# A shared expert's down product summed inside the small-group stage of a two-block transformer kernel, with early loads and the last group's products reordered

## What was changed

The shared down product leaves the first pair of items. Its weights (1 MB) are loaded later, behind the items, into the buffer that held the items' rows; VectorE multiplies them by the block's gate, and eight 512-column matmuls of the program (2 token tiles, 2 halves, 2 parts of the contraction), add the product to the four PSUM banks in which the groups are summed, just ahead of the last group. `shared` is then no longer filled by ScalarE; VectorE's first addition into it becomes a plain scaling. The lanes of the first group are asked for right behind pair 0, and one of its two further pieces ahead of pair 1. The last steps of the shared gate/up product are closed ahead of the first row selection. In the last group both halves of the down product come ahead of both sums. With one weight job fewer, the eight stores that fill `y_dram` are asked for one job earlier each.

```diff
--- before.py
+++ after.py
@@ -195,7 +195,6 @@
     for t in range(2):
         two += [(f"xT5.{2 * t}", A), (f"xT5.{2 * t + 1}", V), (f"route2.{t}", V)]
     two += [("rank2", V), ("shgu.0", V), ("start2", V), ("items2", V), ("shgu.1", V), ("tokens2", V), ("shT", A)]
-    two += [(f"shdown.{n}.{t}", A) for n in range(2) for t in range(2)]
     return [one, two]
 
 
@@ -214,14 +213,14 @@
     two += y_jobs(4, 5) + [("pna", "w_proj_na_2", 0, 1024, 4)]
     two += y_jobs(6, 7) + [("pmla", "w_proj_mla_2", 0, 1024, 4)]
     two += [("wout2.0", "w_out_2", 0, 512, 8), ("wout2.1", "w_out_2", 512, 512, 8),
-            ("route2", "w_router_2", 0, E2, 8), ("shgu", "w_sh_up_2", 0, 2 * FF, 8),
-            ("shdown", "w_sh_down_2", 0, D, 2)]
+            ("route2", "w_router_2", 0, E2, 8), ("shgu", "w_sh_up_2", 0, 2 * FF, 8)]
     return [one, two]
 
 
 Y_CHUNKS = [(NQ0, 512), (NK0, 512), (NV0, 512), (QL0, 416), (GN0, 512), (GN0 + 512, 512),
             (GM0, 512), (GM0 + 512, 512)]
 Z_CHUNKS = [(QI0, 512), (KI0, 72), (Q0, 512), (K0, 512), (V0, 512), (U0, 512)]
+SHARED_DOWN = ("shdown", "w_sh_down_2", 0, D, 2)
 SLOTS = 3
 BANKS = (7, 8)
 
@@ -358,6 +357,7 @@
         part_list = rw1.rearrange("p k n -> p (k n)")[:, 0:4 * (WHOLE + 2)].rearrange("p (g i) -> p g i", g=4).bitcast(U32)
         shared_hidT = kTf[:, 1024:1536].rearrange("p (t f s) -> p t f s", t=2, f=2)
         ysq = yTf[:, 1024:2048].rearrange("p (h n) -> p h n", h=2)
+        shared_w = qT.rearrange("p a s -> p (a s)")
         silq, hidq = PTf[:, 1536:1792], PTf[:, 1792:2048]
         quad_same = yTf[:, 1280:1280 + 4 * E1].rearrange("p (t k e) -> p t k e", t=2, k=2)
         second_half = [kmT_vm[:].rearrange("p a s -> p (a s)"), tmp.rearrange("p t d -> p (t d)"), quad_w[:, 1, 2, :], quad_w[:, 1, 3, :]]
@@ -515,7 +515,7 @@
                 sp.wait_ge(E("moe2_experts_listed"), 1)
                 pairs = pair_count(sp)
 
-                def load_pair(i, again, between=None):
+                def load_pair(i, again=False):
                     experts = []
                     for s in range(2):
                         k = i * 2 + s
@@ -530,8 +530,6 @@
                         experts.append(sp.value_load(item_expert[0:1, bass.ds(k, 1)], min_val=0, max_val=E2 - 1))
                         sp.dma_start(item_gate_up(s).rearrange("p k n -> p (k n)"), A["w2_pack"][bass.ds(experts[s], 1), :, 0:4096].rearrange("o p n -> p (o n)"))\
                             .then_inc(E(f"moe2_gate_up_loaded{s}"), 16)
-                    if between is not None:
-                        between()
                     for s in range(2):
                         if again:
 
@@ -545,7 +543,7 @@
 
                 def load_first_lanes():
 
-                    sp.wait_ge(E("bank_filled"), last_use("shdown"))
+                    sp.wait_ge(E("bank_filled"), last_use("shgu"))
                     sp.wait_ge(E("moe2_experts_listed"), 1)
                     for j in range(4):
                         e = sp.value_load(item_base[0:1, j:j + 1], min_val=0, max_val=E2 - 1)
@@ -554,14 +552,19 @@
 
                             load_down(2, j, e)
 
-                load_pair(0, False)
-                load_pair(1, True, load_first_lanes)
-                sp.wait_ge(E("bank_filled"), group_at["tokens2"][2])
-                sp.wait_ge(E("xn_parts_stored"), 16)
-                sp.wait_ge(E("moe2_experts_listed"), 1)
-                for j in range(2):
+                def load_first_halves(j):
+
+                    sp.wait_ge(E("moe2_experts_listed"), 1)
                     e = sp.value_load(item_base[0:1, j:j + 1], min_val=0, max_val=E2 - 1)
                     load_first_half(j, first_half[j], e)
+
+                load_pair(0)
+                load_first_lanes()
+                sp.wait_ge(E("xn_parts_stored"), 16)
+                load_first_halves(0)
+                load_pair(1, True)
+                sp.wait_ge(E("bank_filled"), group_at["tokens2"][2])
+                load_first_halves(1)
                 with sp.Fori(2, pairs) as i:
                     load_pair(i, True)
                 return pairs
@@ -663,6 +666,8 @@
                     load_first_half(j, quad_w[:, 1, j, :], first[j])
                 lane_after("moe2_down_made", pairs * 2, 2, 0, first)
                 lane_after("moe2_down_made", pairs * 2 + 1, 2, 1, first)
+                sp.wait_ge(E("moe2_rows_copied"), pairs * 2 + 1)
+                sp.dma_start(shared_w, A["pack_shdown"]).then_inc(E("shared_down_loaded"), 16)
 
                 def load_quad(i, experts, lanes):
                     for g, freed in enumerate(("moe2_quad_gate_up_half", "moe2_quad_gate_up_made")):
@@ -728,7 +733,7 @@
             sp.wait_ge(E("xn_parted"), 2)
             sp.dma_start(xn_parts_dram.rearrange("(t p a) n -> p t a n", p=P, a=4), xn_parts.rearrange("p t a k w -> p t a (k w)")).then_inc(E("xn_parts_stored"), 16)
 
-            assert loaded_value("shgu")[0] == 0 and loaded_value("shdown")[0] == 1 and loaded_value("route2")[0] == 2
+            assert loaded_value("shgu")[0] == 0 and loaded_value("route2")[0] == 2
             sp.wait_ge(E("bank_filled"), last_use("route2"))
             pairs = items()
             small_quads(pairs)
@@ -1007,6 +1012,16 @@
             def quads(n, pairs):
 
                 lane = [slice(SLAB * j, SLAB * (j + 1)) for j in range(4)]
+
+                def shared_down():
+
+                    pe.wait_ge(E("shared_down_gated"), 1)
+                    for t in range(2):
+                        for half in range(2):
+                            for f in range(2):
+                                c0 = 1024 * f + 512 * half
+                                nc.tensor.matmul(bank[:, 4 + 2 * t + half, :], shared_hidT[:, t, f, :], shared_w[:, c0:c0 + 512],
+                                                 start=False, stop=False, skip_group_check=True)
 
                 def quad(i, first, last=None):
 
@@ -1056,10 +1071,8 @@
                         tr = nc.tensor.transpose(bank[:, 3, S + t * P:S + (t + 1) * P], sel_gated[:, t, :], ident[:])
                     tr.then_inc(E(f"moe{n}_quad_hidden_turned"), 1)
                     pe.wait_ge(E(f"moe{n}_quad_hidden_copied"), i)
-                    for half in (1, 0):
-                        if half == 0 and last is None:
-
-                            pe.wait_ge(E(f"moe{n}_quad_rows_copied"), i + 1)
+                    def down(half):
+
                         if last is not None:
                             pe.wait_ge(E(f"moe{n}_last_loaded{4 + half}"), 64)
                         else:
@@ -1070,6 +1083,9 @@
                                 mm = nc.tensor.matmul(bank[lane[j], 2 + half, :], hidqT[:, f, lane[j]],
                                                       quad_w[:, 2, j, c0:c0 + 512], start=(f == 0), stop=(f == 1))
                         mm.then_inc(E((f"moe{n}_quad_down_made", f"moe{n}_quad_down_half")[half]), 1)
+
+                    def combined(half):
+
                         if half == 1:
                             pe.wait_ge(E(f"moe{n}_quad_half_copied"), i)
                         else:
@@ -1078,6 +1094,17 @@
                             mm = nc.tensor.matmul(bank[:, 4 + 2 * t + half, :], mix[:, t * P:(t + 1) * P], ysq[:, half, :],
                                                   start=first, stop=False, skip_group_check=True)
                             mm.then_inc(E(f"moe{n}_combined"), 1)
+
+                    down(1)
+                    if last is None:
+                        combined(1)
+
+                        pe.wait_ge(E(f"moe{n}_quad_rows_copied"), i + 1)
+                        down(0)
+                    else:
+                        down(0)
+                        combined(1)
+                    combined(0)
 
                 if n == 2:
 
@@ -1090,6 +1117,8 @@
                 quads_n = quad_count(pe, n)
                 with pe.Fori(3 if n == 1 else 2, quads_n) as i:
                     quad(i, False)
+                if n == 2:
+                    shared_down()
                 quad(quads_n, False, last_quad(pe, n))
 
             def items():
@@ -1117,9 +1146,6 @@
                             mm = nc.tensor.matmul(bank[:, s, :], xT[:, s, k, :], item_gate_up(s)[:, k, :], start=(k == 0), stop=(k == KD - 1))
                         mm.then_inc(E("moe2_gate_up_made"), 1)
 
-                    if first:
-                        pe.wait_ge(E("moe2_hidden_copied"), 1)
-                        shared_down()
                     for s in range(2):
                         pe.wait_ge(E("moe2_hidden_copied"), i * 2 + s + 1)
                         pe.wait_ge(E(f"moe2_down_loaded{s}"), i * 16 + 16)
@@ -1404,14 +1430,6 @@
                 pe.wait_ge(E("shared_hidden_ready"), 2)
                 turn("shT", [hid[:, t, f * P:(f + 1) * P] for t in range(2) for f in range(2)])
 
-            def shared_down():
-
-                copied(pe, "shT")
-                for n in range(2):
```

(28 more changed lines are left out.)

## What the kernel has to compute

```python
def moe_ffn(h, w_router, e_bias, w_eg, w_eu, w_ed, w_sg, w_su, w_sd):
    scores = jax.nn.sigmoid((t @ w_router).astype(jnp.float32))
    ...
    _, eidx = lax.top_k(sel, TOP_K)          # 8 of 64 experts for each token
    ...
    def expert_chunk(args):
        xc, gch = args
        hg = jnp.einsum('cd,edf->cef', xc, w_eg)
        hu = jnp.einsum('cd,edf->cef', xc, w_eu)
        a = jax.nn.silu(hg) * hu * gch[..., None]
        return jnp.einsum('cef,efd->cd', a, w_ed)
    routed = lax.map(expert_chunk, (tc, gc)).reshape(T, D)
    shared = (jax.nn.silu(t @ w_sg) * (t @ w_su)) @ w_sd
    return (routed + shared).reshape(B, S, D)
...
        y_ffn = moe_ffn(h2, ...)
    x = x + gate2 * y_ffn
```

## The kernel as it stood

| what | value |
|---|---|
| time, median of 3 runs | 1162.08 us (1161.39 to 1163.03) |
| the profiled execution's own time | 1158.34 us |
| its span in the profile | 1156.5 us |
| TensorE busy | 1000.9 us, 87% |
| VectorE busy | 451.5 us, 39% |
| ScalarE busy | 215.5 us, 19% |
| GpSimd busy | 158.5 us, 14% |
| DMA, mean rate | 326 GB/s, 376.74 MB |
| mean granted TensorE clock | 0.947 of full speed |

### One profiled run, no edit

One profiled execution on the slowest core, in us unless ns is written; L12 is line 12 of the kernel. 1 busy time (PEld: TensorE's weight loads), 2 busy tenths in 40 slices (PEclk: granted clock), 3 DMA queues, 4 the chain that ended last, 5 costly groups with the idle time before them and its releaser, 6 DMA issues. The chain is left out here.

```text
span 1156.5 us, 12289 instructions
## 1 busy us (share of the span) xinstructions
PE 1000.9 (87%) x4201; PEld 479.4 (41%) x4201; DVE 451.5 (39%) x1018; ACT 215.5 (19%) x460; POOL 158.5 (14%) x209
## 2 busy tenths in 40 slices
PE   7999997897887777599999998889999999984766
PEld 3545543445332222145555545454444444341221
DVE  1796272235121110134825024646244244244315
ACT  2204301321111111211643212011211112100000
POOL 0000011100000000000000000034545545121010
PEclk9999999898998888899999998899999999998879
DMA  9552488989799999961589959759999999999997
GB/s 326 211 202 89 171 320 304 374 350 387 314 410 422 422 422 419 420 158 58 206 307 347 349 241 347 308 199 418 403 378 355 383 352 352 350 418 420 420 417 281
DMA packets 71811, 376.74 MB, mean 326 GB/s; under 512 B 20047, under 2 KB 22347, under 8 KB 41883
## 3 DMA queue, kind: packets, MB, share of 16 engines
q1 hardware_dynamic: 58347, 328.54, 72.5%
q0 software_dynamic: 13424, 47.69, 10.6%
HBM read 338.66 MB, written 48.14 MB: 334 GB/s over the span
## 5 line engine op out<-in xcount | busy, mean ns | idle before, releaser
L878 PE MATMUL bank<-wring,hT 128*128 128x512 f32 (+3 forms) x608 | 249.8, 570 | 7.7 <-DVEq L1724 3.8
L878 PEld LDWEIGHTS bank<-wring,hT 128*128 128x128 f32 x608 | 113.0, 198 | 132.4 <-issue 122.0
L1117 PE MATMUL bank<-wring,qT 128*128 128x512 f32 x352 | 155.1, 593 | 2.5 <-DMA wring<-in_w_pack 2.4
L1041 PE MATMUL bank<-wring,kT 128*32 128x512 f32 x768 | 103.2, 667 | 48.8 <-DMA wring<-in_w_pack 46.1
L1117 PEld LDWEIGHTS bank<-wring,qT 128*128 128x128 f32 x352 | 65.8, 190 | 81.1 <-issue 76.7
L789 POOL DMA_INDIRECT PRT<-xn_parts_dram,part_now x88 | 89.7, 1019 | 39.0 <-issue 23.6
L1133 PE MATMUL bank<-wring,PRT 128*128 128x512 f32 x176 | 79.3, 593 | 0.7 <-ACT hT L1446 0.7
L1070 PE MATMUL bank<-wring,yT 128*32 128x512 f32 x416 | 56.9, 670 | 24.3 <-DMA wring<-in_w_pack 18.0
L1041 PEld LDWEIGHTS bank<-wring,kT 128*32 128x32 f32 x768 | 26.0, 120 | 117.9 <-DMA wring<-in_w_pack 60.7
L1003 PE MATMUL bank<-kT,x 128*128 128x128 f32 x480 | 64.0, 298 | 8.6 <-DVEq L1724 8.2
L878 PE MATMUL bank<-wring,yT 128*128 128x512 f32 x160 | 70.2, 595 | 0.7 <-ACT yT L1446 0.7
(11 more groups left out here) (371 smaller groups left out, 1038.9 us busy)
## 6 DMA issues: line engine op xcount, KB each, us to landing
wring<-in_w_pack SPq DMA_DIRECT2D x154, 1024.0 KB, 15.9
wring<-in_w_pack SPq DMA_DIRECT2D x22, 2048.0 KB, 9.0
y_dram<-gateB SPq DMA_DIRECT2D x8, 4096.0 KB, 19.5
wring<-in_w_ada POOLq DMA_DIRECT2D x24, 1024.0 KB, 7.8
wring<-in_w_pack SPq DMA_DIRECT2D x32, 512.0 KB, 15.4
wring<-in_pack_z.0 SPq DMA_DIRECT2D x1, 2048.0 KB, 10.4
wring<-in_pack_z.2 SPq DMA_DIRECT2D x1, 2048.0 KB, 17.0
wring<-in_pack_z.3 SPq DMA_DIRECT2D x1, 2048.0 KB, 8.8
```

Of the source, the lines that this page charges most:

```text
L878: mm = nc.tensor.matmul(b[:, 0:n], lhs(k, t), w[:, k, c0:c0 + n], start=(k == 0), stop=(k == nk - 1))
L1041: mm = nc.tensor.matmul(bank[lane[j], 0, :], xqT[:, k, lane[j]], w[:, (k % 4) * 512:(k % 4 + 1) * 512], start=(k == 0), stop=(k == KD - 1))
L1117: mm = nc.tensor.matmul(bank[:, s, :], xT[:, s, k, :], item_gate_up(s)[:, k, :], start=(k == 0), stop=(k == KD - 1))
```

## Measured

Change in run time: -0.29%.

| what | before | after |
|---|---|---|
| time, median of 12 runs side by side | 1162.81 us (1157.18 to 1164.19) | 1158.14 us (1156.29 to 1162.00) |
| ratio to before | | 0.9971, interval 0.9958 to 0.9984 |
| the profiled execution's own time | 1158.34 us | 1162.00 us |
| its span in the profile | 1156.5 us | 1160.2 us |

The kernel became faster by 0.29%, about 3.4 us by the ratio (the medians lie 4.7 us apart). The two profiled executions lie on the wrong sides of their medians, the one of before 4.5 us under it and the one of after 3.9 us over it, so their spans say the opposite. I therefore compare stretches, and count from the first matmul of the ranking, a step of the second block's routing ahead of the items, which comes at 720.90 us before and at 725.92 us after (time to it differs from run to run of one kernel: over all traces of this study it was 720.9 to 725.9 us).

A forecast was written before the change was run, and what follows sets the result against it. The prediction took the start of the items as limited by a chain through all engines, the groups by DMA, and the tail's last down product by a landing: -4.0 + 2.5 + 0.7 = -0.8 us, about 1161.2 us, range 1156.5 to 1165.2.

The forecast's parts named there:

- the step on the tail: Last group's tail: the last down product starts on a landing, the first half's sums now run behind it; +0.7 us.
- the same: Outcome for the whole kernel's time: neither faster nor slower than before; chance 0.39.
- the gains of the items: Items of the second block: they end about 4.0 us earlier (2.7 - 1.1 + 2.4).
- The first row selection: Start of the items: shared gate/up matmuls fill part of the 4.87 us TensorE gap ahead of it; about 2.7 us less.
- The idle time of TensorE behind the first items: Where the shared down product leaves: TensorE idles for VectorE and the gather, then may run slowly; 1.1 us charged, an estimate.
- The lanes: Fifth item: lanes asked for some 35 us earlier no longer stand ahead of its weights; the 2.38 us wait goes.
- The load in the groups: Groups, at a full DMA share of 420 GB/s: the 1 MB of shared down weights is now loaded there; +2.5 us.
- the matmuls just fit: Ahead of the last group: about 7 us of shared matmuls should just fit into its waits for weights.

## Review

### Why the sum came near and the step on the tail failed

The prediction was 1161.2 us, 0.8 us faster (0.8 off the 1162.08 us of before is 1161.3), with 1156.5 to 1165.2 as its range. The measured 1158.14 us lie in the range, and the direction is right. The largest chance, 0.39, stood on "the same"; the change is small, but its interval leaves out no change: the ratio is 0.9971 (0.9958 to 0.9984), and 0.9949 (0.9930 to 0.9969) in a repeat. That the sum came near is partly luck: the term of the tail had the wrong sign, and the gains of the items, counted in full, mostly did not reach the end.

**The main cause.** The gain stands on the new order of the last group's steps, in a tail that the shared product ahead of that group makes late. With the old order put back in the second block alone, the rest of the change as it is, the kernel took 1160.32 us (twelve runs) against 1156.83 us for the whole change on the same chip (six runs), 3.5 us more. With the old order in both blocks the ratio to the kernel before was 1.0000 (0.9984 to 1.0017): the rest of the change brought nothing there. With the old order in the second block alone it was 0.9984 (0.9970 to 0.9997), so by the medians of these two runs the rest of the change is worth nothing to 1.8 us. The new order by itself, in the kernel before, gave 0.9992 (0.9975 to 1.0009). So the larger part of the gain takes the order and the rest of the change together.

Two things rest on the traces and not on the times. The first is that it is the second block: with the old order in the first block alone the kernel also measured slower, 1158.90 us, 2.1 us more than the whole change, and the two single-block runs are only 1.4 us apart; but in the traces the old order makes the second block's tail 5.3 us longer, and in the first block the stretch from the last group's first down product to the next block's first transposes 1.4 us shorter (13.1 against 14.5 us). The second is that it is the shared product, of all the rest, that the order needs: no run added the order and the shared product alone to the kernel before, and with the shared product left out and the new order kept the kernel took 0.9959 of before, with 1 MB and 7 us of matmuls less to do.

**How the tail works.** The 7.03 us of shared matmuls ahead of the last group make TensorE late, so that the weights of the last down product have landed when it gets there: in the trace of the whole change both of its halves run as one row of 32 matmuls, 3.64 us, behind a wait of 0.69 us for ScalarE and none for weights. From there on TensorE, VectorE and the store of the output set the end. In the old order each half's sums wait for VectorE to multiply that half by the block's gate (0.79 and 0.82 us in the trace with the old order in the second block); in the new order the gating of one half runs under the product of the other, and of these waits none is left. The trace agrees with the Trainium skill, Perfetto Trace Analysis, section Optimizing Tensor Performance, Matmuls: independent groups of matmuls are to take turns between PSUM banks, so that one bank is emptied while the next group runs. From the first down product to the end both traces with the old order behind the shared product have 16.0 us; of those with the new order four have 10.7 us and one 12.6. In the trace with the old order in the second block 1.6 us of the difference of 5.3 are the two waits. Most of the rest is TensorE's clock: it fell during the first down product, which followed waits of 1.03 and 0.69 us, and the first sums ran at a granted clock of 0.50, the 1.2 GHz level, and took 3.78 us for four matmuls; the whole change had 0.97 over the whole stretch, nearly all of it at the 2.4 GHz level, and eight matmuls in 3.70 us.

The fall itself is not the doing of the steps that were reordered: it starts in the first down product, ahead of the first step that the two orders place differently, and in the run that closed the shared gate/up product behind the row selection again, which has the new order, the clock fell there too (down products of 3.04 and 2.26 us where 1.9 is usual, the second behind a wait of 0.32 us for weights). But the sums behind them were at full speed again (eight in 3.70 us), and the tail was 12.6 us. With the fall in both, the new order's tail is 3.4 us shorter. Whether the order also makes the fall rarer is not shown.

**The step that failed: the order of the last group, put at 0.7 us slower.** It took the last down product to start on a landing, the end of its weights' transfer, as in the trace of before, where it starts at 1147.94 us with 0.18 us of waiting for weights; then moving the first half's sums behind it only lengthens the tail. The prediction itself added 7 us of TensorE work ahead of that product and did not ask whether the landing would still come last. It did not: the sign of the term turned, and 3.5 us faster came in its place (1156.83 us with the new order in the second block, 1160.32 us with the old one). The tail it described is found in the new order alone in the kernel before, where both down products wait for weights (1.60 and 1.41 us), and in the first block's last group (1.65 us).

**The first row selection, put at 2.7 us faster: no effect on the time.** The prediction read a slow row selection (6.53 us behind 4.87 us of idle, 3.84 us elsewhere). Filling the gap did make it 3.84 us, and the first item started 2.7 us earlier from the ranking, the routing step ahead of the items. But the first gate/up product then stood behind an idle of 2.74 us and in this trace took 8.58 us, where 7.13 is usual. In the repeat it took 7.13 us behind the same idle; there the gather that the third item needs was issued 1.5 us earlier and took 7.87 us instead of 4.60, so that the third item started at 68.3 us from the ranking, against 66.6 in the first trace and 69.4 before. With the gap reopened the row selection took 5.29 us, the product 7.13, the third item came at 66.6 us, and the time was 0.9967 of before (0.9950 to 0.9984), no worse than the whole change. The prediction carried the gain past a gather whose length it did not put into the sum.

**The idle time of TensorE behind the first items, put at 1.1 us slower: right in kind, no cost.** TensorE idled 6.98 us for the gather's rows and ran the next twelve matmuls in 6.62 us instead of 5.32. The row selection behind them still waited 0.56 us for VectorE, so it cost nothing. In the repeat the idle was 10.23 us, the twelve matmuls took 7.24 us and left no wait, and the row selection started 11.5 us behind the gather's landing, as in the first trace.

**The lanes, put at 2.4 us faster: the wait went, but nothing of it is seen at the end.** The wait of 2.38 us is gone. The lanes were asked for 42 us earlier (13.2 against 55.4 us from the ranking), but how much of it they did is not shown. With the lanes asked for behind the second pair's gate/up weights again and the rest unchanged, the wait was 0.17 us; but they were asked for 48.4 us from the ranking, not 55.4 as in the kernel before, where they waited for the shared down product. The fifth item then started 2.1 us later than in the first trace of the whole change, mostly for a slower gather, and 0.3 us later than in its repeat; the end came 0.2 us later, and the time was 0.9976 (0.9958 to 0.9995). The prediction passed the items' gain on to the end in full. In the groups DMA is at a full share (419 GB/s): of the 5.5 us by which the first group started earlier the trace of the whole change keeps 2.2 by the second group's down product, and its repeat 0.9 of 3.7.

**The load in the groups, put at 2.5 us slower: sign right, size not settled.** With the shared product and its load left out the kernel took 1156.85 us, ratio 0.9959, 1.4 us below the whole change by the ratios, and the intervals overlap. That the matmuls just fit was right: the tail was 27.3 us without them and 27.1 with them.

**What stays open.** From the ranking to the end the traces of the whole change show 434.3 and 434.0 us against 435.6 before, 1.3 to 1.6 us, while the times show 3.4 and 5.9 by the ratios. The traces with the old order in the second block show 438.3 us, more than before, and their times do not. The one trace of the kernel before is of an execution of 1158.34 us, 4.5 us under its median of 1162.81, so the missing part may be what that execution happened to save. No run tells. Nor was it tried whether the eight stores of `y_dram`, asked for one job earlier each, have a part in it.

### What to carry to other kernels

When a change adds work ahead of a wait for data, ask first whether that wait is still there; every term that rests on "this starts on a landing" has to be read again with the added work in place. Where one engine is late and the data are there, put independent products one behind the other and let the other engine's pass over the first run under the second; where a landing comes last, fill the wait ahead of it with whatever is ready. A stage limited by DMA takes back what an earlier stage gained, so an early gain counts only by what the last landing keeps of it.

### What the runs showed of the hardware

Low-clock stretches of TensorE move between executions of one kernel: in two traces of the whole change the same 16 matmuls of the first gate/up product took 7.13 us at a granted clock of 1.00 and 8.58 us at 0.82, both behind an idle of 2.7 us. The Trainium skill, TensorE: Matmul & The Clock Gate, Part 1, says that the count of slow matmuls varies from run to run; these traces agree. The time to the ranking was 720.9 us in one of them and 725.9 in the other, for reasons that were not looked into. A pair of single traces is no measure for 3 us in 1160 here.

The gather ahead of the third item took 4.60 us from its issue to its landing in one trace of the whole change and 7.87 us in another; over the other traces it was 4.67 to 8.25 us, 6.24 in the kernel before. In the two traces of the whole change and in that of the kernel before, the third item started 15.2 us behind its landing.
